# Three edits around the out-projection of a two-layer hybrid block: the order of the last attention head's copies, the order of the first products, and the place of the norm weight

## The chip, the cores and the metric

The kernel runs on one NeuronCore of one Trainium2 chip. The metric is device time in microseconds for one launch, lower is better. Engines are named as in the profile: PE is TensorE (PEld its weight loads), DVE is VectorE, ACT is ScalarE, POOL is GpSimd, SP is the engine that issues most transfers.

## What is computed

The input is x of 512 tokens by 1024 features; everything is float32, and there are two layers. Each layer has four mixers of 256 features each (a block-sparse attention "moba", a state-space scan "ssd", a matrix-memory recurrence "mlstm", a latent attention "mla"), whose outputs are joined and projected back; then a routed mixture of 16 experts follows. Cut to what matters:

```python
for l in range(2):
    h = rms_norm(x, norm_mix_g[l])
    proj = h @ w_in[l]
    y_a, y_b, y_c, y_d = moba(proj), ssd(proj), mlstm(proj), mla(proj)   # 512 x 256 each
    x = x + concatenate([y_a, y_b, y_c, y_d], -1) @ w_out[l]             # the out-projection
    h2 = rms_norm(x, norm_ffn_g[l])                                      # mean of squares, root, weight
    x = x + hier_moe(h2, ...)
return rms_norm(x, final_norm_g)
```

`rms_norm(x, g)` is `x * rsqrt(mean(x*x) + eps) * g`.

## The kernel before

Each layer is a block of the mixers (`mixers`), then blocks of the experts (`moe`), with a barrier of all engines between blocks. Inside `mixers` one list, written by `schedule()`, names the steps in order; every engine walks through the same list and runs its own part of each step, in that order. Engines meet through one counting semaphore each (`tensor.done`, `scalar.done`, `vector.done`, `gpsimd.done`): `then_inc(..., step(name))` marks a point, `wait_ge(..., at(name))` waits for it. A list order is therefore also the order of each engine's queue.

There are eight attention heads, four of moba and four of mla, and for a head `a`: `att_a` is the scores on PE and their row maxima on DVE; `att_e` the exponentials on ACT and, behind them, the reciprocal (L1042) and four scalings (L1047) of the probabilities on DVE; `att_b` the transposes of the probabilities on PE (three groups t0, t1, t2 in banks 5, 7, 5) and the copies of the result to `probT`, t0 and t2 on ACT, t1 as two copies on DVE (L1054, L1055); `att_c` the product with the values on PE, which waits for all three. The loop places `att_a` and `att_e` of the next head around `att_b` of the present one, and then the steps of `between`.

Those steps prepare the out-projection. `fin_c` (DVE, L1077) writes the normalised ssd and mlstm outputs, k-tiles 2 to 5 of `mixed`, as n0 to n3. Of the eight k-tiles, 0 to 3 are multiplied as a sum of three products of rounded operands: `out_high` and GpSimd split the weight into `out_hi` and `out_lo`, `out_split(j)` (DVE, L1066 and L1068) splits two k-tiles of `mixed` into `mixed_hi` and `mixed_lo`; `out_split(0)` takes the moba half, `out_split(1)` n0 and n1. K-tiles 4 to 7 are multiplied as plain float32, with the third part of `w_out` in `v_aug` and the fourth in `conv`; 6 and 7 are the mla outputs. `mixed_hi` and `mixed_lo` lie in the tiles `w_hi` and `w_lo`, `out_hi` and `out_lo` in `hT_hi` and `hT_lo`, and the profile shows them under those names.

`out` on PE runs over four token tiles i, two halves of 512 columns and eight k-tiles into bank 2i + half. On DVE it adds both banks to the residual `x_tm` (L1086, step x{i}); ACT squares and sums the tile (L219) and takes the root (L221, step rms{i}); DVE takes the reciprocal (L227) and writes `h_tm` in one instruction with the column and the weight row `g_row` (L232). The helper without a weight has L230 in its place; other norms of the kernel use it. All matrix products of the block go through one line, L431, and most copies of ACT through L684.

Of the kernel before, what the change touches and what calls it, by code (L numbers as in the profile page):

```python
# [20 lines left out]
ALU = mybir.AluOpType  # L21
# [3 lines left out]
P = 128  # L25
D = 1024
KD = D // P
T = 512
NT = T // P
# [93 lines left out]
def schedule():  # L123

    s = [("norm", None)]
    s += [("proj", "small"), ("gates_a", None), ("proj", "x0"), ("gates_b", None), ("proj", "x1"), ("gates_c", None)]
    s += [("silu", "x0"), ("proj", "B0"), ("silu", "x1"),
          ("proj", "B1"), ("silu", "B0"), ("proj", "C0"), ("silu", "B1"), ("gate_cols", None), ("proj", "C1"),
          ("silu", "C0"), ("xdt", None), ("split_rows", None), ("proj", "mq0"), ("silu", "C1"), ("proj", "mq1"), ("silu", "mq0"), ("proj", "mk0"),
          ("silu", "mq1"), ("proj", "mk1"), ("silu", "mk0")]  # L130
    fill = [("proj", "aq0"), ("proj", "aq1"), ("proj", "ak0"), ("proj", "ak1"), ("projT", "av0"), ("projT", "av1"),
            ("proj", "cq0"), ("proj", "cq1"), ("proj", "ckv"), ("proj", "z0"), ("proj", "z1"),
            ("proj", "mo0"), ("proj", "mo1")]
    for h in range(H):
        s += [("ssd_a", h)]
        s += [("projT", "mv0"), ("silu", "mk1"), ("projT", "mv1")] if h == 0 else [fill.pop(0)]
        s += [("ssd_b", h // 2)] if h % 2 else []
    for h in range(H):
        s += [("ml_a", h), fill.pop(0)] + ([fill.pop(0)] if h == 2 else [])
        s += [("ml_b", h)]  # L140

    heads = [(kind, h) for kind in ("moba", "mla") for h in range(H)]
    s += [("att_a", heads[0]), fill.pop(0), ("att_e", heads[0]), fill.pop(0)]
    between = {0: [fill.pop(0), ("mla_norm", None)], 1: [("mla_up", None)], 2: [fill.pop(0)], 3: [fill.pop(0), ("fin_a", None)],
               4: [("out_high", 0)], 5: [("fin_b", None), ("out_high", 1)], 6: [("fin_c", None), ("out_split", 0)], 7: [("out_split", 1)]}
    for n, head in enumerate(heads):
        following = heads[n + 1:n + 2]
        s += [("att_a", a) for a in following] + [("att_b", head)] + [("att_e", a) for a in following]
        s += between.get(n, []) + [("att_c", head)]
        if ("fin_b", None) in between.get(n, []):  # L150
            s += [("fin_ms", None)]
    s += [("out", None)]
    assert not fill
    return s
# [62 lines left out]
def root_mean_square(act, scalar, x, scratch, ms, eps, i):  # L217

    act.activation(scratch, x, ACT.Square, accum_out=ms[:, i:i + 1]).then_inc(scalar.done, scalar.step())  # L219
    act.wait_ge(scalar.done, scalar.n)  # L220
    act.activation(ms[:, NT + i:NT + i + 1], ms[:, i:i + 1], ACT.Sqrt, scale=1.0 / D, bias=eps[:, :]).then_inc(scalar.done, scalar.step(f"rms{i}"))  # L221


def normalise(dve, scalar, vector, x, out, ms, i, gain=None):

    dve.wait_ge(scalar.done, scalar.at(f"rms{i}"))
    dve.reciprocal(ms[:, 2 * NT + i:2 * NT + i + 1], ms[:, NT + i:NT + i + 1]).then_inc(vector.done, vector.step())  # L227
    dve.wait_ge(vector.done, vector.n)
    if gain is None:
        dve.tensor_scalar(out, x, ms[:, 2 * NT + i:2 * NT + i + 1], None, ALU.mult).then_inc(vector.done, vector.step(f"h{i}"))  # L230
    else:
        dve.scalar_tensor_tensor(out, x, ms[:, 2 * NT + i:2 * NT + i + 1], gain, ALU.mult, ALU.mult).then_inc(vector.done, vector.step(f"h{i}"))  # L232
# [70 lines left out]
def mixers(nc, A, known, seen, layer, bank, C, ident_bf, neg_bf, pick, cos_t, sin_t, rows1, rows2, par, pcol,  # L303
           arena, x_tm, h_tm, ms, eps):
    plan = schedule()
    with ExitStack() as ctx:
# [3 lines left out]
        tensor, scalar, vector, gpsimd = steps = engine_steps(nc, ctx, known, "mix")  # L310
# [14 lines left out]
        mixed = sb("mixed", [P, KD, T])  # L325
# [9 lines left out]
        conv = sb("conv", [P, 10, T])  # L335
# [4 lines left out]
        cols = sb("cols", [P, NT, P])  # L340
# [9 lines left out]
        g_row = qT[:, :, :].rearrange("p j t -> p (j t)")  # L350
# [13 lines left out]
        w_out_at = [ring[:, (NSL + j) % 2, :, :].rearrange("p k n -> p (k n)") for j in range(2)]  # L364
        w_out_at += [v_aug[:, :, :, :].rearrange("p i h d -> p (i h d)"), conv[:, 2:6, :].rearrange("p n t -> p (n t)")]
        w_out_in = [(slot_in[(NSL + j) % 2], 16 * ((NSL + j) // 2 + 1)) for j in range(2)] + [(slot_in[2], 16), (slot_in[3], 16)]
# [3 lines left out]
        out_hi, out_lo = (t[:, :, :].rearrange("p k t -> p (k t)").rearrange("p (k d) -> p k d", d=D) for t in (hT_hi, hT_lo))  # L370
        mixed_hi, mixed_lo = (t[:, :, :, :].rearrange("p a k n -> p (a k n)").rearrange("p (k t) -> p k t", t=T) for t in (w_hi, w_lo))
# [15 lines left out]
        with nc.Block() as block:  # L387
# [32 lines left out]
            def _(pe):  # L420
# [9 lines left out]
                def mm(out, lhsT, rhs, start, stop):  # L430
                    return pe.matmul(out, lhsT, rhs, start=start, stop=stop, skip_group_check=True)  # L431
# [215 lines left out]
                    fin_b(_, (2, 3))  # L647

                def out(_):
                    pe.wait_ge(vector.done, vector.at("n3"))  # L650
                    pe.wait_ge(vector.done, vector.at("mixed_lo1"))
                    pe.wait_ge(gpsimd.done, gpsimd.at("out_lo1"))
                    pe.wait_ge(scalar.done, scalar.at("att_y('moba', 1)"))
                    for arrived, count in w_out_in:
                        pe.wait_ge(arrived, count)
                    for i in range(NT):
                        claim(2 * i, vector, f"x{i}")
                        claim(2 * i + 1, vector, f"x{i}")
                        for half in range(2):
                            for k in range(KD):  # L660
                                if i + half == 0 and k == 6:
                                    pe.wait_ge(scalar.done, scalar.at("att_y('mla', 1)"))
                                at = (k % 2) * D + half * 512
                                out, tokens, cols = bank[2 * i + half][:, :], slice(i * P, (i + 1) * P), slice(half * 512, half * 512 + 512)
                                if k < KD // 2:
                                    mm(out, mixed_hi[:, k, tokens], out_hi[:, k, cols], k == 0, False)
                                    mm(out, mixed_hi[:, k, tokens], out_lo[:, k, cols], False, False)
                                    m = mm(out, mixed_lo[:, k, tokens], out_hi[:, k, cols], False, False)
                                else:
                                    m = mm(out, mixed[:, k, tokens], w_out_at[k // 2][:, at:at + 512], False, k == KD - 1)  # L670
                        m.then_inc(tensor.done, tensor.step(f"out{i}"))

                do = dict(norm=norm, proj=proj, projT=projT, gate_cols=gate_cols, xdt=xdt_, ssd_a=ssd_a, ssd_b=ssd_b,
# [1 line left out]
                          fin_b=fin_b, fin_ms=fin_ms, out=out)  # L675
# [5 lines left out]
            def _(act):  # L681
# [184 lines left out]
                def out(_):  # L866
                    for i in range(NT):
                        act.wait_ge(vector.done, vector.at(f"x{i}"))

                        root_mean_square(act, scalar, x_tm[:, i, :], h_tm[:, i, :], ms, eps, i)  # L870

                do = dict(norm=norm, proj=proj, projT=projT, gates_a=gates_a, gates_b=gates_b, gates_c=gates_c, silu=silu, gate_cols=gate_cols, ssd_a=ssd_a,
                          ml_a=ml_a, ml_b=ml_b, att_e=att_e, att_b=att_b, att_c=att_c, mla_norm=mla_norm, mla_up=mla_up,
# [6 lines left out]
            def _(dve):  # L880
# [182 lines left out]
                def out_split(j):  # L1063

                    dve.wait_ge(scalar.done, scalar.at("att_y('moba', 1)"))
                    dve.tensor_copy(mixed_hi[:, 2 * j:2 * j + 2, :], mixed[:, 2 * j:2 * j + 2, :]).then_inc(vector.done, vector.step())  # L1066
                    dve.wait_ge(vector.done, vector.n)
                    dve.tensor_tensor(mixed_lo[:, 2 * j:2 * j + 2, :], mixed[:, 2 * j:2 * j + 2, :], mixed_hi[:, 2 * j:2 * j + 2, :].bitcast(F32), ALU.subtract)\  # L1068
                        .then_inc(vector.done, vector.step(f"mixed_lo{j}"))
# [9 lines left out]
                def out(_):  # L1079
                    dve.wait_ge(x_again, 16)  # L1080
                    dve.wait_ge(gain_in, 16)
                    for i in range(NT):
                        dve.wait_ge(tensor.done, tensor.at(f"out{i}"))
                        for half in range(2):
                            part = x_tm[:, i, half * 512:(half + 1) * 512]
                            m = dve.tensor_tensor(part, part, bank[2 * i + half][:, :], ALU.add)  # L1086
                        m.then_inc(vector.done, vector.step(f"x{i}"))
                        normalise(dve, scalar, vector, x_tm[:, i, :], h_tm[:, i, :], ms, i, g_row)

                do = dict(norm=norm, proj=proj, gates_a=gates_a, gates_b=gates_b, gate_cols=gate_cols, xdt=xdt_, split_rows=split_rows, ssd_a=ssd_a, ssd_b=ssd_b,  # L1090
                          ml_a=ml_a, ml_b=ml_b, att_a=att_a, att_e=att_e, att_b=att_b, mla_norm=mla_norm, mla_up=mla_up,
                          fin_c=fin_c, out_high=out_high, out_split=out_split, out=out)
# [751 lines left out]
```

## Time and profile before

| | us |
|---|---|
| median of 3 runs | 1165.08 |
| lowest and highest | 1164.36, 1165.24 |
| the profiled execution, its own time | 1165.01 |
| its span, first to last instruction | 1163.3 |
| mean granted TensorE clock | 0.933 |

The profile is of one execution. Times in it are counted from the first instruction. A row of the timeline gives the start, the duration, the engine, the line, the operation, what is written and read, and in brackets the idle time before it and what ended that. Layer 0's mixers end near 356 us, layer 1's near 923 us.

### The profile page before, as it was taken

The page shows a single profiled execution, that of the slowest core. Times are in us where ns is not written, and L with a number is a line of the kernel's source. Part 1 is how long each engine was busy: PE and PEld are TensorE (multiplying, and loading weights), DVE is VectorE, ACT ScalarE, POOL GpSimd, SP SyncE. Part 2 cuts the span into 40 slices and gives each one's busy share as a digit, 9 for nine tenths or more (in the row PEclk, how much of TensorE's full clock was granted, in tenths as well). Part 3 has the DMA queues.
Part 4 walks back from the last instruction along what each step waited for, and adds up shares of the span by engine and source line. Part 5 has one row for each costly group of instructions (what it writes and reads, how often), then busy time and mean ns, then how long its engine had stood idle before and what let it go on. Part 6 is the DMA issues. An engine that isn't in the chain of part 4 may idle for free. (4 is left out here: it accounts for less than half of the span.)

```text
span 1163.3 us, 12020 instructions
## 1 busy us (share of the span) xinstructions
PE 990.1 (85%) x4264; PEld 683.3 (59%) x4265; DVE 647.5 (56%) x955; ACT 518.5 (45%) x886; POOL 248.8 (21%) x188
## 2 busy tenths in 40 slices
PE   2999999997895699999189999999979849999960
PEld 2787676554463566666077867665546526777630
DVE  5795245535313577776459824545451246777736
ACT  5536433636103365664264463354441126555622
POOL 1454223106000211110244331430410010111002
PEclk9999999999997699999689999999989869999985
DMA  5437111102107889994562720220030288999925
GB/s 191 173 101 262 40 55 70 72 1 76 52 1 280 330 314 412 416 417 182 181 223 77 248 109 19 73 89 21 1 127 0 77 331 325 410 407 412 369 74 217
DMA packets 50782, 210.42 MB, mean 181 GB/s; under 512 B 4256, under 2 KB 18848, under 8 KB 34336
## 3 DMA queue, kind: packets, MB, share of 16 engines
q1 hardware_dynamic: 43808, 184.45, 41.2%
q0 software_dynamic: 6912, 25.17, 5.9%
q8 instruction: 36, 0.59, 0.2%
q14 instruction: 26, 0.21, 0.1%
HBM read 171.85 MB, written 37.75 MB: 180 GB/s over the span
## 5 line engine op out<-in xcount | busy, mean ns | idle before, releaser
L1511 DVE TENSOR_TENSOR gu_lo<-w_gu,gu_hi 128x2048 fp32r<-128x2048 f32 x64 | 146.5, 2291 | 89.0 <-ACT gu_hi L1383 89.0
L1108 POOL TENSOR_TENSOR w_lo<-ring,w_hi 128x512 fp32r<-128x512 f32 x104 | 140.0, 1357 | 240.3 <-ACT w_hi L684 240.3
L431 PE MATMUL bank<-hT_hi,w_hi 128*128 128x512 f32 x416 | 171.1, 411 | 10.1 <-ACT conv L684 5.5
L431 PE MATMUL bank<-hT_hi,w_lo 128*128 128x512 f32 x416 | 162.7, 391 | 0.0
L431 PE MATMUL bank<-hT_lo,w_hi 128*128 128x512 f32 x416 | 162.6, 391 | 0.0
L1383 ACT ACTIVATE gu_hi<-w_gu 128x2048 fp32r<-128x2048 f32 x64 | 122.3, 1913 | 76.8 <-PE bank L1280 76.8
L1280 PE MATMUL bank<-w_down,hidT 128*128 128x512 f32 x256 | 115.4, 593 | 1.5 <-ACT hidT L1408 1.5
L1280 PE MATMUL bank<-gu_hi,xT_hi 128*128 128x512 f32 x256 | 105.8, 413 | 6.4 <-DVE xT_lo L1516 6.4
L1271 POOL DMA_INDIRECT xe<-h,idx x32 | 41.8, 1306 | 298.2 <-DVE ye L1578 214.6
L1280 PE MATMUL bank<-gu_lo,xT_hi 128*128 128x512 f32 x256 | 102.6, 401 | 0.0
L1280 PE MATMUL bank<-gu_hi,xT_lo 128*128 128x512 f32 x256 | 102.4, 400 | 0.0
L431 PEld LDWEIGHTS bank<-hT_hi,w_hi 128*128 128x128 f32 x416 | 78.5, 189 | 33.2 <-issue 8.0
L431 PEld LDWEIGHTS bank<-hT_lo,w_hi 128*128 128x128 f32 x416 | 78.5, 189 | 18.3 <-issue 3.3
L431 PEld LDWEIGHTS bank<-hT_hi,w_lo 128*128 128x128 f32 x416 | 78.4, 188 | 16.8
L431 PE MATMUL bank<-arena 128*64 128x512 f32 (+3 forms) x192 | 66.3, 487 | 13.7 <-DVE arena L1055 10.3
L219 ACT ACTIVATE arena<-arena 128x1024 f32<-128x1024 f32 x20 | 21.1, 1055 | 124.8 <-DVE arena L1086 89.1
L684 ACT ACTIVATE w_hi<-ring 128x512 fp32r<-128x512 f32 x104 | 63.7, 626 | 26.3 <-PE bank L431 23.2
L1280 PEld LDWEIGHTS bank<-w_down,hidT 128*128 128x128 f32 x256 | 46.3, 190 | 48.0 <-issue 45.9
L900 DVE SCALAR_TENSOR_TENSOR conv<-raw,par,conv 128x512 f32<-128x512 f32 x60 | 67.5, 1125 | 2.1
L1280 PEld LDWEIGHTS bank<-gu_hi,xT_hi 128*128 128x128 f32 x256 | 49.8, 195 | 17.7 <-DVE xT_lo L1516 8.2
L684 ACT ACTIVATE arena<-bank 128x256 f32<-128x256 f32 (+2 forms) x60 | 30.2, 510 | 64.1 <-PE bank L583 52.6
L431 PEld LDWEIGHTS bank<-arena 128*64 128x64 f32 (+1 forms) x192 | 28.1, 166 | 50.2 <-issue 44.1
(245 smaller groups left out, 1649.6 us busy)
## 6 DMA issues: line engine op xcount, KB each, us to landing
w_gu<-in_w_moe SPq DMA_DIRECT2D x64, 1024.0 KB, 11.5
w_down<-in_w_moe SPq DMA_DIRECT2D x32, 1024.0 KB, 8.0
ring<-in_w_in SPq DMA_DIRECT2D x24, 1024.0 KB, 4.9
y<-ye SPq DMA_DIRECT2D x32, 512.0 KB, 7.0
y<-zeros SPq DMA_DIRECT2D x2, 5120.0 KB, 20.6
residual<-arena SPq DMA_DIRECT2D x2, 2048.0 KB, 12.0
ring<-in_w_out SPq DMA_DIRECT2D x4, 1024.0 KB, 4.9
arena<-residual SPq DMA_DIRECT2D x2, 2048.0 KB, 7.9
```

What stands on the lines that cost most here:

```text
L219: act.activation(scratch, x, ACT.Square, accum_out=ms[:, i:i + 1]).then_inc(scalar.done, scalar.step())
L431: return pe.matmul(out, lhsT, rhs, start=start, stop=stop, skip_group_check=True)
L684: act.activation(out, src, func, **kw).then_inc(scalar.done, scalar.step(name))
L900: ins = dve.scalar_tensor_tensor(cv[name], src(j), pcol("conv_w", 4 * n + j), cv[name], ALU.mult, ALU.add)
L1108: pool.tensor_tensor(w_lo[:, n % 2, HALF[part], :], ring[:, slot % 2, HALF[part], at:at + P], w_hi[:, n % 2, HALF[part], :].bitcast(F32), ...
L1271: pool.indirect_dma_start(xe[:, at, :], None, A["h2"], bass.IndirectOffsetOnAxis(ap=idx1[:, at:at + 1], axis=0)).then_inc(xe_in[at], 16)
L1280: return pe.matmul(out, lhsT, rhs, start=start, stop=stop, skip_group_check=True)
L1383: act.activation(w_hi[:, part, :], w_gu[:, e % GU_AHEAD, part, :], ACT.Copy).then_inc(scalar.done, scalar.step(f"w_hi{part}{e}"))
L1511: tt(w_lo[:, part, :], w_gu[:, e % GU_AHEAD, part, :], w_hi[:, part, :].bitcast(F32), ALU.subtract).then_inc(vector.done, vector.step(f"w_ ...
```

## The change

`out_split(0)` moves from behind the last head's scalings and `fin_c` to behind the copies of the head before (ahead of `att_e` of the last head). `fin_c` moves from ahead of the last head's `att_b` to behind it. `out_split(1)` stays behind `fin_c` and now waits for n1, which lies directly ahead of it. On PE the out-projection waits first only for n3 and the third part of `w_out`, runs the k-tiles 4 and 5 of the token tiles 0 and 1, both halves, and then waits for the rest and goes on; the products are the same ones. The norm multiplies the tile by the weight row in an instruction of its own, between the adds and the reciprocal, and the final one multiplies by the column alone; the squares' unused output goes to `conv` instead of `h_tm`.

```diff
     between = {0: [fill.pop(0), ("mla_norm", None)], 1: [("mla_up", None)], 2: [fill.pop(0)], 3: [fill.pop(0), ("fin_a", None)],
-               4: [("out_high", 0)], 5: [("fin_b", None), ("out_high", 1)], 6: [("fin_c", None), ("out_split", 0)], 7: [("out_split", 1)]}
+               4: [("out_high", 0)], 5: [("fin_b", None), ("out_high", 1)], 7: [("fin_c", None), ("out_split", 1)]}
     for n, head in enumerate(heads):
         following = heads[n + 1:n + 2]
-        s += [("att_a", a) for a in following] + [("att_b", head)] + [("att_e", a) for a in following]
+        s += [("att_a", a) for a in following] + [("att_b", head)] + ([("out_split", 0)] if n == 6 else []) + [("att_e", a) for a in following]
         s += between.get(n, []) + [("att_c", head)]
...
                 def out(_):
+                    def product(i, half, k, first):
+                        at = (k % 2) * D + half * 512
+                        out, tokens, cols = bank[2 * i + half][:, :], slice(i * P, (i + 1) * P), slice(half * 512, half * 512 + 512)
+                        if k < KD // 2:
+                            mm(out, mixed_hi[:, k, tokens], out_hi[:, k, cols], first, False)
+                            mm(out, mixed_hi[:, k, tokens], out_lo[:, k, cols], False, False)
+                            return mm(out, mixed_lo[:, k, tokens], out_hi[:, k, cols], False, False)
+                        return mm(out, mixed[:, k, tokens], w_out_at[k // 2][:, at:at + 512], first, k == KD - 1)
+
                     pe.wait_ge(vector.done, vector.at("n3"))
-                    pe.wait_ge(vector.done, vector.at("mixed_lo1"))
-                    pe.wait_ge(gpsimd.done, gpsimd.at("out_lo1"))
-                    pe.wait_ge(scalar.done, scalar.at("att_y('moba', 1)"))
-                    for arrived, count in w_out_in:
-                        pe.wait_ge(arrived, count)
-                    for i in range(NT):
+                    pe.wait_ge(*w_out_in[2])
+                    for i in range(2):
                         claim(2 * i, vector, f"x{i}")
                         claim(2 * i + 1, vector, f"x{i}")
                         for half in range(2):
-                            for k in range(KD):
+                            for k in (4, 5):
+                                product(i, half, k, k == 4)
+                    pe.wait_ge(vector.done, vector.at("mixed_lo1"))
+                    pe.wait_ge(gpsimd.done, gpsimd.at("out_lo1"))
+                    for n in (0, 1, 3):
+                        pe.wait_ge(*w_out_in[n])
+                    for i in range(NT):
+                        if i >= 2:
+                            claim(2 * i, vector, f"x{i}")
+                            claim(2 * i + 1, vector, f"x{i}")
+                        for half in range(2):
+                            for k in (0, 1, 2, 3, 6, 7) if i < 2 else range(KD):
                                 if i + half == 0 and k == 6:
                                     pe.wait_ge(scalar.done, scalar.at("att_y('mla', 1)"))
...
+                                m = product(i, half, k, i >= 2 and k == 0)
                         m.then_inc(tensor.done, tensor.step(f"out{i}"))
...
-                        root_mean_square(act, scalar, x_tm[:, i, :], h_tm[:, i, :], ms, eps, i)
+                        root_mean_square(act, scalar, x_tm[:, i, :], conv[:, 0:2, :].rearrange("p n t -> p (n t)"), ms, eps, i)
...
                 def out_split(j):
 
                     dve.wait_ge(scalar.done, scalar.at("att_y('moba', 1)"))
+                    if j:
+                        dve.wait_ge(vector.done, vector.at("n1"))
...
                         m.then_inc(vector.done, vector.step(f"x{i}"))
-                        normalise(dve, scalar, vector, x_tm[:, i, :], h_tm[:, i, :], ms, i, g_row)
+                        dve.wait_ge(vector.done, vector.n)
+                        dve.tensor_tensor(h_tm[:, i, :], x_tm[:, i, :], g_row, ALU.mult).then_inc(vector.done, vector.step())
+                        normalise(dve, scalar, vector, h_tm[:, i, :], h_tm[:, i, :], ms, i)
```

## Rows read from the trace of the kernel before

**Rows 1.** The page: the span, and the busy time of each engine.

```profile
span 1163.3 us, 12020 instructions
PE 990.1 (85%) x4264; PEld 683.3 (59%) x4265; DVE 647.5 (56%) x955; ACT 518.5 (45%) x886; POOL 248.8 (21%) x188
```

**Rows 2.** The timeline of layer 0, VectorE around the last head.

```profile
291.36 0.18 DVE L1042 RECIPROCAL mx<-mx 128x4 f32<-128x4 f32 x1 [2.75 <-ACT tri L838]
...
292.77 2.73 DVE L1077 SCALAR_TENSOR_TENSOR mixed<-conv,par,rs 128x512 f32<-128x512 f32 x4
...
295.42 0.69 DVE L1066 CAST w_hi<-mixed 128x1024 fp32r<-128x1024 f32 x1
296.14 1.22 DVE L1068 TENSOR_TENSOR w_lo<-mixed,w_hi 128x1024 fp32r<-128x1024 f32 x1
297.28 0.55 DVE L1054 COPY arena<-bank 128x384 f32<-128x384 f32 x1
297.75 0.28 DVE L1055 COPY arena<-bank 128x128 f32<-128x128 f32 x1
```

**Rows 3.** The same timeline, TensorE and ScalarE, from the head before to the opening.

```profile
288.91 0.38 ACT L684 ACTIVATE arena<-bank 128x256 f32<-128x256 f32 x1 [0.53 <-PE bank L583]
...
289.55 2.34 PE L431 MATMUL bank<-arena 128*64 128x512 f32 x8 [0.68 <-ACT arena L684]
...
292.21 1.06 PE L583 MATMUL bank<-const,tri 128*128 128x128 f32 x8 [0.32 <-DVE tri L1047]
...
294.06 0.38 ACT L684 ACTIVATE arena<-bank 128x256 f32<-128x256 f32 x1 [0.53 <-PE bank L583]
...
298.13 3.74 PE L431 MATMUL bank<-arena 128*64 128x512 f32 x8 [4.11 <-DVE arena L1055]
...
301.80 0.50 PE L431 MATMUL bank<-hT_hi,w_hi 128*128 128x512 f32 x1
```

**Rows 4.** The timeline of layer 1, the same stretch.

```profile
858.03 0.18 DVE L1042 RECIPROCAL mx<-mx 128x4 f32<-128x4 f32 x1 [2.76 <-ACT tri L838]
...
859.55 1.65 PE L583 MATMUL bank<-const,tri 128*128 128x128 f32 x8
...
861.89 0.38 ACT L684 ACTIVATE arena<-bank 128x256 f32<-128x256 f32 x1 [0.53 <-PE bank L583]
...
864.80 3.71 PE L431 MATMUL bank<-arena 128*64 128x512 f32 x8 [2.94 <-DVE arena L1055]
...
868.44 0.50 PE L431 MATMUL bank<-hT_hi,w_hi 128*128 128x512 f32 x1
```

**Rows 5.** Windows: length, busy time by engine, granted clock, DMA share, GB/s.

```profile
289.00:291.00 2.00, 1.45 (x4) 0.60 (x5) 0.00 (x0) 2.00 (x8) 0.00 (x0) 1.00 1.03 416
...
298.00:300.00 2.00, 1.87 (x3) 0.65 (x4) 1.85 (x3) 0.00 (x0) 0.00 (x0) 0.50 0.00 0
306.00:348.00 42.00, 42.00 (x139) 25.95 (x138) 8.20 (x12) 5.62 (x10) 0.00 (x0) 1.00 0.00 0
...
858.00:860.00 2.00, 2.00 (x7) 1.14 (x6) 1.94 (x6) 0.00 (x0) 0.00 (x0) 0.50 1.02 420
```

**Rows 6.** The timeline of layer 0, the last tile of the out-projection.

```profile
352.77 1.06 ACT L219 ACTIVATE arena<-arena 128x1024 f32<-128x1024 f32 x1 [10.86 <-DVE arena L1086]
...
353.95 0.29 ACT L221 ACTIVATE ms<-ms,eps 128x1 f32<-128x1 f32 x1
...
354.47 1.28 DVE L232 SCALAR_TENSOR_TENSOR arena<-arena,ms,qT 128x1024 f32<-128x1024 f32 x1
...
356.88 0.43 SPq L1233 DMA_DIRECT2D h<-arena  x1
```

**Rows 7.** The same timeline, one weight load of a plain float32 product.

```profile
350.39 0.19 PEld L431 LDWEIGHTS bank<-conv,mixed 128*128 128x128 f32 x1 [0.24 <-issue]
```

**Rows 8.** The line of the late weight transfers: first and last issue.

```profile
L412 SPq DMA_DIRECT2D v_aug<-in_w_out x2: 328/380/432, 213.7 to 780.7; - x2
```

**Rows 9.** The line of the final product without a weight: duration in ns.

```profile
L230 DVE TENSOR_SCALAR arena<-arena,ms x12: 752/753/754, 12.0 to 1150.0; 128x1024 f32<-128x1024 f32 x12
```

More of the change, by code:

```diff
@@ L659, in out @@
                         for half in range(2):
-                            for k in range(KD):
+                            for k in (4, 5):
[10 more added lines that the diff above has]
+                            for k in (0, 1, 2, 3, 6, 7) if i < 2 else range(KD):
                                 if i + half == 0 and k == 6:
                                     pe.wait_ge(scalar.done, scalar.at("att_y('mla', 1)"))
[L663 to L670, printed above, removed]
+                                m = product(i, half, k, i >= 2 and k == 0)
                         m.then_inc(tensor.done, tensor.step(f"out{i}"))
```

## The prediction

> **What bounds the kernel now.** I read the page first, then the timeline of the stretch that the diff touches, once in each layer, then the granted clock of that stretch, and last the single lines whose price the sum needs. The page says that TensorE is busy 85% of the span [rows 1]. That average is no answer by itself: what counts is which wait ends last at the place that is edited.
>
> The place is the last attention head, ('mla', 3), and the out-projection behind it. In layer 0 VectorE finishes the copies of the head before and is then idle for 2.75 us, from 288.61 to 291.36, when ScalarE's exponentials release the reciprocal of the last head [rows 2]. After the four scalings VectorE goes on with `fin_c` (292.77, 2.73 us) and `out_split(0)` (295.42 and 296.14), and only then comes to the two copies of the last head, which end at 298.03 [rows 2]. TensorE had filled their bank at 293.27 (292.21 + 1.06); ScalarE had copied its own share by 294.44 (294.06 + 0.38) [rows 3]. The row of the last `att_c` names what it waited for: 4.11 us of idle, released by VectorE's copy at L1055 [rows 3]. It then takes 3.74 us, and the out-projection opens right behind it at 301.80 and keeps TensorE busy to the end of the stage [rows 3, 5]. So a VectorE queue order, not TensorE, sets when the out-projection opens, and each microsecond taken from that opening is a microsecond of the span.
>
> Layer 1 has the same queue: the reciprocal at 858.03, the last `att_c` at 864.80 after 2.94 us of idle, the opening at 868.44 [rows 4]. From reciprocal to opening it is 10.44 us in layer 0 and 10.41 in layer 1, since the VectorE chain between is the same.
>
> The clock matters for the length of the last `att_c`. In layer 0 the granted clock is 1.00 for the head before (eight products in 2.34 us) and 0.50 for the last one (3.74 us), after the idle gap [rows 3, 5]; these are the two levels 2.4 and 1.2 GHz. In layer 1 it has also fallen once before, in 858 to 860, so that the transposes of the last head take 1.65 us and end at 861.20 where layer 0 needs 1.06 [rows 3 to 5]. That earlier fall followed the same kind of short gaps after which layer 0 kept 1.00.
>
> The second place is the end of the out-projection. ScalarE squares the last tile at 352.77, as soon as VectorE's last adds release it, and its root ends at 354.24 (353.95 + 0.29); VectorE then takes its reciprocal and one instruction of 1.28 us that multiplies by the reciprocal and by the weight row [rows 6]. The next stage's first transfer, the store of h2, waits for it, at 356.88 [rows 6].
>
> **`out_split(0)` ahead of the last scalings.** It costs 0.69 + 1.22 us, 1.94 with the gap between the two [rows 2]. Its input is the moba half, finished long before. It now starts at about 288.63 and ends at about 290.57, 0.79 us before the reciprocal is released at 291.36. I cost it at nothing: the cover is VectorE's idle 2.75 us [rows 2]; layer 1 shows 2.76 there [rows 4]. Without that cover it would push the scalings, and all behind them, by up to 1.94 us in each layer.
>
> **The last head's copies ahead of `fin_c`.** VectorE is free at 292.77 and the bank is full at 293.27. The two copies took 0.75 us (297.28 to 298.03) [rows 2], so they end at 294.02 instead of 298.03. Now ScalarE's copy is later, at 294.44; from such an end to the first product of `att_c` took 0.26 us for the head before (288.91 + 0.38 to 289.55) [rows 3], so `att_c` starts at 294.70 instead of 298.13. TensorE's idle is then about 0.7 us instead of 4.11. For the length of `att_c` the bounds are 2.34 and 3.74 us [rows 3]; I take 2.34 in both layers, because the nearest row, the head before it with an idle of 0.68 us just ahead, ran so. It ends at 297.04.
>
> **What is late next.** The opening needs `n3`, the last result of `fin_c`: 294.02 + 2.73 = 296.75 [rows 2], 0.3 us before `att_c` is done, so the two arrive nearly together and `att_c` still decides. The opening stands at 297.05 instead of 301.80: 4.75 us gained in layer 0. In layer 1 the transposes end at 861.20 and ScalarE's copy at 862.27 (861.89 + 0.38) [rows 4]; `att_c` starts at 862.53 and ends at 864.87, `n3` is there at 861.20 + 0.75 + 2.73 = 864.68, and the opening comes at 864.90 instead of 868.44: 3.54 us.
>
> **The opening with plain float32 products.** Nothing is added: eight of the 64 (half, k) products come first and the same number is missing later; both kinds keep their operands. One plain product is two records, 0.43 us apart (a weight load of 0.19 behind 0.24 of idle) [rows 7], so the opening lasts 8 x 0.86 = 6.9 us. It needs the third part of `w_out`, issued at 213.7, 83 us ahead [rows 8], and banks 0 to 3, whose last readers ran before the reciprocal. What it buys is cover for `out_split(1)`: that runs 296.75 to 298.7 now, and the split products need it only at 303.9. Without the opening they would wait some 1.7 us in each layer. All other arrivals (`out_lo1`, the rest of `w_out`) are needed at 303.9, later than the old opening at 301.80, and there they were in time. The wait on `n1` in `out_split(1)` stands behind `n3` in VectorE's order and costs nothing; behind it in the queue are only the adds of tile 0, 15 us later. Tile 0 is finished later than now, tile 3 at the same distance from the opening, and only tile 3 sets the end.
>
> **The weight ahead of the root.** Each tile gets one more VectorE instruction of 1.22 us (a two-tensor operation of 128x1024, as in `out_split`) [rows 2] and its final 1.28 us [rows 6] become a product with one column, 0.75 us by the row of the same helper without a weight [rows 9]. For the last tile the new instruction runs from 352.77 to 353.99, beside ScalarE, 0.25 us before the root ends at 354.24. Saved: 1.28 - 0.75 = 0.53 us a layer. If it did not fit beside ScalarE, at worst its whole 1.22 us would follow, a loss of 0.69; a gain beyond 0.53 is excluded, as the root's end does not move. I take 0.53, since the rows show 0.25 us to spare. The scratch of the squares only changes its address.
>
> **The sum.** 4.75 + 3.54 + 2 x 0.53 = 9.35 us. The profiled execution took 1165.01 us (span 1163.3 [rows 1]); the median of the three runs is 1165.08, so the same sum serves both: 1165.0 - 9.35 = 1155.7 us. Everything behind is released by the end of the stage and moves along.
>
> The unknown is the clock. If layer 1 does not fall early, it gains what layer 0 does: 2 x 4.75 + 1.06 = 10.56, 1154.5 us. If both layers fall early as layer 1 does now, it is 2 x 3.54 + 1.06 = 8.14, 1156.9 us. With the half microsecond by which the runs differ, the forecast's own range is 1154.0 to 1157.4.
>
> On this the Trainium skill has a rule, "TensorE: Matmul & The Clock Gate", section "What's actually happening": the clock is throttled by default and recent activity releases it, and what watches the activity runs freely, not from the kernel's start. By that rule layer 0 and layer 1 can trade places from one execution to the next; the sum would then be anywhere between 1154.5 and 1156.9 rather than one number. The trace agrees so far: the same gaps left 1.00 in one layer and 0.50 in the other [rows 5].
>
> **The rivals.** *The clock stays low over the last `att_c`* although the gap is shut. For it: it fell in layer 1 after short gaps [rows 5]. Against it: TensorE is busier than now all through this stretch. Price 1.40 us a layer (3.74 - 2.34): 1158.5. If the opening pays the same once more, 1161.3. Chance 0.12.
>
> *The moved split does not fit* and pushes the reciprocal by up to 1.94 us a layer: 1155.7 + 3.9 = 1159.6. Against it stand 0.79 us to spare in both layers. Chance 0.03.
>
> *The change does not reach the end*: the expert stage is not released by this path, and half or more is given back: 1160.3 or later. Against it: the transfers of that stage are issued only after the last product with the weight [rows 6]. Chance 0.05.
>
> *Slower than before*: the out-projection, opened early, runs at 1.2 GHz for long. Each microsecond of it at the low level does half a microsecond's work, so the gain of 9.35 is gone when the low level lasts 9.4 us in each layer from the opening on; at 15 us a layer the time is 1170.7. For it: the opening now follows a stretch with gaps. Against it: the granted clock is 1.00 from 306 to 348 in the projection as it is [rows 5], and the new opening has no gaps. Chance 0.04.
>
> **How the numbers follow.** The forecast has 0.76, the rivals 0.12, 0.03, 0.05 and 0.04. The range 1153.9 to 1158.6 holds the forecast and the nearer half of the first rival, some 0.8. About 0.2% (2.3 us) is what a measurement of this kernel can tell from no change. Faster by more: the forecast, the first two rivals and part of the third, 0.93; within it 0.04; slower 0.03.
>
> **What would show it.** Right: the last `att_c` is released by ScalarE's copy and not by VectorE, starts some 3.3 us after the reciprocal, and takes 2.3 us; the out-projection opens with the `v_aug` products 5.7 us after the reciprocal in layer 0 (10.4 now), 5.7 to 6.9 in layer 1; `out_split(0)` stands in VectorE's gap before the reciprocal; no wait between the opening and the split products; the last tile ends in 0.75 us behind the root. Wrong: a granted clock of 0.50 over `att_c` or the opening, a wait on `n3` well after `att_c`, a late reciprocal, or an expert stage that is longer than now.

## The result, and the profile after

| | median us | lowest to highest | runs | ratio to the runs of before beside it |
|---|---|---|---|---|
| before | 1164.72 | 1162.9 to 1166.67 | 6 | |
| changed | 1154.03 | 1150.7 to 1157.57 | 6 | 0.9905 [0.9888, 0.9922] |

The brackets behind a ratio are its 95% interval. Faster by 11.1 us by the ratio, where 9.35 was forecast (a ratio of 0.992). The forecast of 1155.7 us is 1.7 above the median, which lies 0.1 us inside the low end of the range; taken by the ratio from the 1164.72 beside it, the time is 1153.7, just below that end. The profiled execution took 1150.7 us, the shortest of the six; its page:

```profile
span 1149.0 us, 12028 instructions
PE 978.7 (85%) x4264; PEld 674.6 (59%) x4265; DVE 654.0 (57%) x963; ACT 518.8 (45%) x886; POOL 246.6 (21%) x188
```

TensorE's share is unchanged, 85%, though its stretch lost its longest gap: the share does not show the change; the timeline does. Layer 0 of the changed kernel, answering to [rows 2, 3] (`out_split` is now L1077 and L1079, the reciprocal L1051, the copies L1063 and L1064, `fin_c` L1088, ScalarE's copies L693):

```profile
288.14 0.68 DVE L1077 CAST w_hi<-mixed 128x1024 fp32r<-128x1024 f32 x1
288.86 1.23 DVE L1079 TENSOR_TENSOR w_lo<-mixed,w_hi 128x1024 fp32r<-128x1024 f32 x1
...
290.97 0.18 DVE L1051 RECIPROCAL mx<-mx 128x4 f32<-128x4 f32 x1 [0.89 <-ACT tri L847]
...
292.99 0.56 DVE L1063 COPY arena<-bank 128x384 f32<-128x384 f32 x1 [0.53 <-PE bank L583]
...
293.47 0.28 DVE L1064 COPY arena<-bank 128x128 f32<-128x128 f32 x1
293.67 2.73 DVE L1088 SCALAR_TENSOR_TENSOR mixed<-conv,par,rs 128x512 f32<-128x512 f32 x4
293.67 0.38 ACT L693 ACTIVATE arena<-bank 128x256 f32<-128x256 f32 x1 [0.53 <-PE bank L583]
...
294.20 2.34 PE L431 MATMUL bank<-arena 128*64 128x512 f32 x8 [0.57 <-ACT arena L693]
...
296.47 0.30 PEld L431 LDWEIGHTS bank<-v_aug,mixed 128*128 128x128 f32 x2 [0.17 <-DVE mixed L1088]
296.47 7.13 PE L431 MATMUL bank<-v_aug,mixed 128*128 128x512 f32 x16
...
297.03 1.23 DVE L1079 TENSOR_TENSOR w_lo<-mixed,w_hi 128x1024 fp32r<-128x1024 f32 x1
...
303.04 0.79 PE L431 MATMUL bank<-hT_hi,w_hi 128*128 128x512 f32 x1
```

The first split sits in VectorE's idle gap and leaves 0.89 us of the 2.75 [rows 2]. The bracket of the last `att_c` has changed from 4.11 us behind VectorE's copy [rows 3] to 0.57 behind ScalarE's. The opening comes 5.50 us after the reciprocal instead of 10.44, is dense (16 records, until the split products at 303.04), and the second split ends at 298.26 under it. Layer 1, answering to [rows 4]:

```profile
850.96 0.18 DVE L1051 RECIPROCAL mx<-mx 128x4 f32<-128x4 f32 x1 [0.89 <-ACT tri L847]
...
851.80 1.07 PE L583 MATMUL bank<-const,tri 128*128 128x128 f32 x8 [0.32 <-DVE tri L1056]
...
854.18 2.34 PE L431 MATMUL bank<-arena 128*64 128x512 f32 x8 [0.56 <-ACT arena L693]
...
856.45 7.13 PE L431 MATMUL bank<-v_aug,mixed 128*128 128x512 f32 x16
```

It is the same as layer 0: opening 5.49 us after the reciprocal, transposes in 1.07 us where before had 1.65. The clock had not fallen ahead of the head this time. The windows, answering to [rows 5], show 1.00 over the last `att_c` and the projection:

```profile
295.00:297.00 2.00, 2.00 (x8) 0.98 (x7) 2.00 (x4) 0.42 (x1) 0.00 (x0) 1.00 0.00 0
300.00:344.00 44.00, 44.00 (x149) 27.75 (x148) 10.28 (x15) 5.62 (x10) 0.00 (x0) 1.00 0.00 0
```

The end of layer 0's stage, answering to [rows 6]:

```profile
347.60 1.06 ACT L219 ACTIVATE conv<-arena 128x1024 f32<-128x1024 f32 x1 [10.86 <-DVE arena L1097]
347.60 1.22 DVE L1100 TENSOR_TENSOR arena<-arena,qT 128x1024 f32<-128x1024 f32 x1
...
348.78 0.29 ACT L221 ACTIVATE ms<-ms,eps 128x1 f32<-128x1 f32 x1
349.11 0.16 DVE L227 RECIPROCAL ms<-ms 128x1 f32<-128x1 f32 x1 [0.28 <-ACT ms L221]
349.31 0.75 DVE L230 TENSOR_SCALAR arena<-arena,ms 128x1024 f32<-128x1024 f32 x1
...
351.19 0.43 SPq L1246 DMA_DIRECT2D h<-arena  x1
```

From the squares to the store it is 3.59 us, 4.11 before [rows 6]: 0.52 less. The weight's product ends at 348.82, ScalarE's root at 349.07.

Where the difference of the two profiled spans, 14.3 us, lies is best seen from three marks: the reciprocal of the last head (R) and the store of h2 (S), in each layer. Their distances in every profile of this study are below, in us. The two columns R to S hold the edited work, but for the moved split and the products of the last experiment, which lie ahead of R inside idle gaps; the other three columns are called unedited:

| profile | start to R | R to S, layer 0 | S to R | R to S, layer 1 | S to end | the three unedited together |
|---|---|---|---|---|---|---|
| before | 291.4 | 65.52 | 501.2 | 65.49 | 239.8 | 1032.3 |
| before, again | 293.8 | 66.28 | 498.6 | 65.57 | 239.7 | 1032.1 |
| changed | 291.0 | 60.22 | 499.8 | 60.19 | 237.9 | 1028.6 |
| changed, again | 295.2 | 61.37 | 499.7 | 60.21 | 238.0 | 1032.9 |
| changed, third | 292.5 | 61.45 | 502.1 | 61.30 | 238.4 | 1032.9 |
| order alone | 292.3 | 65.34 | 501.3 | 62.46 | 239.4 | 1032.9 |
| first split alone | 293.3 | 62.25 | 499.0 | 62.27 | 239.4 | 1031.8 |
| without the norm's part | 292.0 | 60.74 | 502.0 | 61.87 | 238.5 | 1032.5 |
| norm's part alone | 292.0 | 66.27 | 498.8 | 65.42 | 239.2 | 1030.0 |
| norm's part, again | 291.7 | 64.97 | 500.4 | 65.61 | 237.4 | 1029.4 |
| gap filled | 292.3 | 64.16 | 498.5 | 64.12 | 238.0 | 1028.8 |
| products in the wait | 292.0 | 59.61 | 500.9 | 59.61 | 237.9 | 1030.8 |
| gaps before filled | 290.9 | 60.19 | 499.3 | 60.21 | 238.5 | 1028.7 |
| the same, again | 293.3 | 60.21 | 501.3 | 60.21 | 237.7 | 1032.3 |

Between the first profiles of the two kernels the edited stretches give 10.6 us (5.30 each); the other 3.7 us are the unedited stretches, which vary by as much: what lies ahead of the first R takes 290.9 to 295.2; the three profiles of the one changed kernel alone have 291.0 to 295.2.

### The profile page after: what moved, and what is told of

It is laid out like the page before. It is cut to its first block and busy times, and to the rows that moved or that the text cites. A ratio compares the mean times of both kernels' runs of the same rounds, so it can differ in the third digit from the quotient of the medians.

```text
span 1149.0 us, 12028 instructions
## 1 busy us (share of the span) xinstructions
PE 978.7 (85%) x4264; PEld 674.6 (59%) x4265; DVE 654.0 (57%) x963; ACT 518.8 (45%) x886; POOL 246.6 (21%) x188
## 5 line engine op out<-in xcount | busy, mean ns | idle before, releaser
L693 ACT ACTIVATE w_hi<-ring 128x512 fp32r<-128x512 f32 x104 | 63.8, 627 | 26.4 <-PE bank L431 23.9
L431 PE MATMUL bank<-arena 128*64 128x512 f32 (+3 forms) x192 | 62.4, 465 | 7.8 <-DVE arena L1064 3.3
L693 ACT ACTIVATE arena<-bank 128x256 f32<-128x256 f32 (+2 forms) x60 | 30.2, 510 | 60.7 <-PE bank L583 50.0
L1293 PEld LDWEIGHTS bank<-gu_hi,xT_lo 128*128 128x128 f32 x256 | 48.8, 191 | 10.8
L1293 PEld LDWEIGHTS bank<-gu_lo,xT_hi 128*128 128x128 f32 x256 | 49.1, 192 | 9.3
## 6 DMA issues: line engine op xcount, KB each, us to landing
w_gu<-in_w_moe SPq DMA_DIRECT2D x64, 1024.0 KB, 11.1
```

Source lines behind the costliest of these rows:

```text
L693: act.activation(out, src, func, **kw).then_inc(scalar.done, scalar.step(name))
```

## The experiments

Several profiles show an *early fall* of the clock: the granted clock goes from 1.00 to about 0.50 (2.4 to 1.2 GHz) over the `att_c` of the head before, ahead of R, and that `att_c` takes 3.4 to 4.0 us instead of 2.34.

**Order alone**: the list of the changed kernel and the wait on n1, with the projection and the norm of before.

```diff
+               7: [("fin_c", None), ("out_split", 1)]}
+        s += ... + [("att_b", head)] + ([("out_split", 0)] if n == 6 else []) + ...
```

> The order of the list alone; the out-projection and the norm stay as before. Distances are counted from the last head's reciprocal (R); before, the projection opens 10.4 us behind it in both layers. Queue theory (VectorE's order holds the last att_c): att_c starts 3.3 us and ends 5.5 us behind R, as in the changed kernel, but the opening then waits for mixed_lo1, which ends about 7.3 us behind R; it opens at R + 7.4, a gain of 3.0 us a layer, 6 us in all (ratio 0.995). Clock theory (most of the gain is the last att_c and the opening leaving 1.2 GHz): TensorE has an idle gap again, ahead of the opening, and the projection's first products run at the low level, so that 1.4 us a layer or less is left, under 3 us in all (ratio 0.9975 or more).

Measured: ratio 0.9946 [0.9930, 0.9961], 6.3 us. The timeline, R and the last `att_c` of layer 0, and the openings of both layers:

```profile
292.28 0.18 DVE L1042 RECIPROCAL mx<-mx 128x4 f32<-128x4 f32 x1 [0.90 <-ACT tri L838]
...
296.64 2.34 PE L431 MATMUL bank<-arena 128*64 128x512 f32 x8 [0.56 <-ACT arena L684]
...
300.92 0.47 PE L431 MATMUL bank<-hT_hi,w_hi 128*128 128x512 f32 x1 [1.94 <-DVE w_lo L1070]
...
866.25 0.47 PE L431 MATMUL bank<-hT_hi,w_hi 128*128 128x512 f32 x1 [1.82 <-DVE w_lo L1070]
```

The stall behind the last head became one in front of the projection, on the second split, 1.8 to 1.9 us, as the queue theory has it. Layer 1 opened 7.38 us behind its R (858.87) and gained 3.0 us. In layer 0 the clock had fallen early, and it fell again in the projection's opening:

```profile
303.00:305.00 2.00, 2.00 (x7) 1.52 (x6) 0.00 (x0) 0.00 (x0) 0.00 (x0) 0.50 0.00 0
```

That left layer 0 with 65.34 from R to S, hardly a gain in this execution. So the clock theory's case does occur, in one layer of two here.

**Without the norm's part**: the changed kernel with L232 and the old scratch put back.

```diff
-                        dve.tensor_tensor(h_tm[:, i, :], x_tm[:, i, :], g_row, ALU.mult)...
-                        normalise(dve, scalar, vector, h_tm[:, i, :], h_tm[:, i, :], ms, i)
+                        normalise(dve, scalar, vector, x_tm[:, i, :], h_tm[:, i, :], ms, i, g_row)
```

> Order and opening, without the norm's part. From R to the store of h2 it is 65.5 us before and 60.2 in the changed kernel. Both layers alike: opening at R + 5.5, from R to the store 60.7 us in each layer, 9.8 us gained in all (ratio 0.9915). If the second layer keeps an early fall of the clock, as the prediction's sum has it: opening at R + 5.5 in layer 0 and R + 6.9 in layer 1, 8.3 us in all (ratio 0.993).

Measured: 0.9906 [0.9884, 0.9927], not to be told from the whole change. Layer 0 opened at R + 5.49. Layer 1 had an early fall:

```profile
852.90 3.83 PE L431 MATMUL bank<-arena 128*64 128x512 f32 x8 [0.68 <-ACT arena L693]
854.71 0.18 DVE L1051 RECIPROCAL mx<-mx 128x4 f32<-128x4 f32 x1 [0.89 <-ACT tri L847]
...
856.66 1.09 PE L583 MATMUL bank<-const,tri 128*128 128x128 f32 x8
...
859.06 2.34 PE L431 MATMUL bank<-arena 128*64 128x512 f32 x8 [0.56 <-ACT arena L693]
```

The `att_c` of the head before took 3.83 us instead of 2.34 and held back the transposes of the last one; the opening came at R + 6.62 (predicted 6.87 for such a layer), and R to S was 1.13 us longer than in layer 0. The last `att_c` ran at the full level again.

**The norm's part alone**, on the kernel before, with the squares' output in `conv`.

```diff
-                        normalise(dve, scalar, vector, x_tm[:, i, :], h_tm[:, i, :], ms, i, g_row)
+                        dve.tensor_tensor(h_tm[:, i, :], x_tm[:, i, :], g_row, ALU.mult)...
+                        normalise(dve, scalar, vector, h_tm[:, i, :], h_tm[:, i, :], ms, i)
```

> The norm's part alone, all else as before. By the sum: from the root of the last tile to the store 0.53 us less in each layer, 1.06 us in all (ratio 0.9991). If the new instruction does not fit beside ScalarE: no gain or up to 1.4 us lost. It keeps the old order, so it is also a second look at the old stretch: whether the clock falls early in layer 1 again, and whether R to the opening is 10.4 us with or without that fall.

> The norm's part alone once more; the first time the ratio was 0.9979 (2.4 us) where the rows account for 1.06. If the rest was the spread of the unedited stretches: between 0.998 and 1.000 this time, and from the last adds to the store 0.53 us less again. If the norm's part does more than the rows show: 0.998 or less again, and some stretch outside the projection's end must be shorter in this profile too.

Measured: 0.9979 [0.9969, 0.9989] and 0.9978 [0.9962, 0.9994]: 2.4 and 2.6 us, where the rows give 1.06. From the opening to S layer 1 has 54.6 us (867.90 to 922.46) instead of 55.1 (868.44 to 923.52). The other 1.4 us are not found in an edited stretch: the unedited ones are at 1030.0 and 1029.4. By the sign that the second expectation gave (0.998 or less again, and a shorter stretch elsewhere) the part does more than the rows show. Against it, the unedited stretches are no lower here than in other profiles, and the whole change is no faster with this part than without it. Which of the two holds stays open. As a second look at the old order, R to the last `att_c` is 6.76 or 6.77 us in all four layers. The clock fell early in layer 0 both times, in layer 1 neither time:

```profile
291.96 0.18 DVE L1042 RECIPROCAL mx<-mx 128x4 f32<-128x4 f32 x1 [2.75 <-ACT tri L838]
...
298.73 4.50 PE L431 MATMUL bank<-arena 128*64 128x512 f32 x8 [2.80 <-DVE arena L1055]
...
303.16 0.80 PE L431 MATMUL bank<-hT_hi,w_hi 128*128 128x512 f32 x1
```

Here the low level lasted over the whole `att_c` (4.50 us), and the opening came at R + 11.20: the stretch of before is not constant either.

**The first split alone**, with the wait on n1.

```diff
+               6: [("fin_c", None)], 7: [("out_split", 1)]}
+        s += ... + [("att_b", head)] + ([("out_split", 0)] if n == 6 else []) + ...
```

> Only out_split(0) moves ahead of the last scalings; fin_c stays ahead of the last copies. Queue theory: VectorE's copies end 1.9 us earlier than before, the last att_c starts at R + 4.85 instead of R + 6.8 and the projection opens at R + 7.2 to 8.6 (the first if att_c runs at the full clock), mixed_lo1 being ready at R + 6.9: 1.9 us a layer without and 3.3 with the clock's part, 3.8 to 6.6 us in all. Clock theory: TensorE's gap is 2.2 us instead of 4.1 and the clock stays up, so the larger figure. If the moved split did not fit into VectorE's gap, R itself would be later by up to 1.9 us and the gain near nothing.

Measured: 0.9950 [0.9936, 0.9963], 5.8 us; R to S 62.25 and 62.27. Layer 1:

```profile
854.60 0.18 DVE L1042 RECIPROCAL mx<-mx 128x4 f32<-128x4 f32 x1 [0.89 <-ACT tri L838]
...
859.50 2.34 PE L431 MATMUL bank<-arena 128*64 128x512 f32 x8 [2.24 <-DVE arena L1055]
...
861.77 0.50 PE L431 MATMUL bank<-hT_hi,w_hi 128*128 128x512 f32 x1
```

One move in the list gives more than half of the gain: 1.9 us of stall (R + 4.90 instead of 6.77) and 1.4 of the clock, since the gap left (2.24 us; 0.96 in layer 0, where the clock had fallen early) left the last `att_c` at 2.34 us in both layers. Both theories had this figure, so the run prices the move and does not choose between them.

**The clock by itself**: before, with three products of constants whose result nobody reads in TensorE's gap.

```diff
+                    if a == ("mla", 3):
+                        claim(1, scalar, "ln3")
+                        for _ in range(3):
+                            mm(bank[1][:, :], C["ident"], const[:, 0:4, :].rearrange("p n t -> p (n t)"), True, True)
```

> The kernel before with three unneeded float32 products of constants into a bank that is free, just ahead of the last att_c, 2.6 us inside TensorE's idle gap (2.9 to 4.1 us); VectorE's order is untouched, so this prices the clock alone. If the fall of the clock comes from the gap: the last att_c starts at R + 6.8 as before but takes 2.34 us instead of 3.7 to 4.5; the projection opens at R + 9.1, 1.3 us or more earlier a layer, 2.6 us in all. If the clock falls at that place anyway, nothing changes.

Measured: 0.9975 [0.9957, 0.9993], 2.9 us. Layer 0:

```profile
292.29 0.18 DVE L1046 RECIPROCAL mx<-mx 128x4 f32<-128x4 f32 x1 [2.75 <-ACT tri L842]
...
294.79 2.74 PE L431 MATMUL bank<-const 128*128 128x512 f32 x6
...
299.06 2.34 PE L431 MATMUL bank<-arena 128*64 128x512 f32 x8 [1.52 <-issue]
...
301.32 0.50 PE L431 MATMUL bank<-hT_hi,w_hi 128*128 128x512 f32 x1
```

The last `att_c` starts at R + 6.77 as ever, but takes 2.34 us, and the projection opens at R + 9.03. So of the 4.9 us a layer some 3.5 are stall and 1.4 the clock that the stall cost (up to 2.2 where the kernel before opens at R + 11.20).

**More products into the wait**: the changed kernel with six split products moved from the projection to ahead of the last `att_c`.

```diff
+                    if a == ("mla", 3):
+                        pe.wait_ge(vector.done, vector.at("mixed_lo0"))
+                        pe.wait_ge(gpsimd.done, gpsimd.at("out_lo0"))
+                        pe.wait_ge(*w_out_in[0])
+                        claim(0, vector, "x0")
+                        for k in (0, 1):
+                            product(0, 0, k, k == 0)
...
```

> The changed kernel with six split products (k-tiles 0 and 1 of tile 0, first half), which have all they need, moved ahead of the last att_c into the 0.56 us in which TensorE still waits for ScalarE's copy. They take 1.37 us, so att_c starts some 0.8 us later and the projection has 1.37 us less to do: from R to the store 59.7 instead of 60.2 us a layer, 1.1 us in all, below what the timing can tell. If the later att_c costs more than the products save (its copy feeds k-tile 7), R to the store is 60.2 or more.

Measured: R to S 59.61 in both layers, 0.6 us less than the changed kernel in a layer without an early fall. The time, 0.9934 [0.9917, 0.9951], is if anything the worse one beside the changed kernel's 0.9923 of the same batch, and can't tell the two apart: 1.2 us are below the spread. By the edited stretches it is the better version, by the time that is not shown.

**The same kernels again.**

> The changed kernel, unaltered, profiled and timed once more. If the gain is that of the edited stretches (from R to the store of h2: 65.5 us before, 60.2 in a layer without an early fall of the clock, 61.4 to 61.9 in a layer with one): 8.3 to 10.6 us in all, 1154.1 to 1156.4, with the three unedited stretches together 1030 to 1033 us as in the other profiles. If the changed kernel also shortens what is not edited, as its first profile has it (1028.6 against 1032.3): those stretches are near 1028.6 again and the time is near 1151.

> The kernel before, unaltered, profiled and timed once more, for how much one execution differs from the next. If the early fall of the clock ahead of the last head belongs to chance: it may stand in layer 0, in layer 1, in both or in none this time, while R to the last att_c stays 6.77 us in both layers. If it belongs to layer 1: it stands there again. The ratio should be 1.000 within its interval.

> The changed kernel a third time. By the stretches (65.4 to 66.3 us before, 60.2 without and 61.4 with an early fall of the clock) the gain is 8 to 11.5 us, ratio 0.990 to 0.993, and the early fall stands in at most one or two of the layers, by chance. If the first measurement's 0.9905 was the true size: 0.9905 again. If the prediction's sum was: 0.992.

Measured: changed 0.9923 [0.9897, 0.9949] (median 1155.23), then 0.9909 [0.9886, 0.9931] (1154.87); before 1.0003 [0.9991, 1.0016]. The mean of the three ratios of the changed kernel is 0.9912, 10.2 us of 1165. The clock fell early in layer 0 of the second profile and in both layers of the third; in the repeated kernel before in neither. Layer 0 of the second, with the granted clock (0.51) of the early fall in the first line:

```profile
293.00:295.00 2.00, 1.64 (x2) 0.52 (x3) 1.25 (x2) 2.00 (x9) 0.00 (x0) 0.51 1.02 420
...
293.36 3.86 PE L431 MATMUL bank<-arena 128*64 128x512 f32 x8 [0.67 <-ACT arena L693]
295.18 0.18 DVE L1051 RECIPROCAL mx<-mx 128x4 f32<-128x4 f32 x1 [0.89 <-ACT tri L847]
...
297.16 1.09 PE L583 MATMUL bank<-const,tri 128*128 128x128 f32 x8
...
299.56 2.34 PE L431 MATMUL bank<-arena 128*64 128x512 f32 x8 [0.56 <-ACT arena L693]
```

The opening is at R + 6.65, and R to S 61.37 instead of 60.21 in layer 1 of the same execution. The fall belongs to chance, not to layer 1: it stood in 9 of the 24 layers of the twelve profiles that leave the gaps of the head before as they are.

**Those gaps filled**: the changed kernel with two products of constants, whose result nobody reads, in the head before.

```diff
+                        if n == 2 and a == ("mla", 2):
+                            claim(1, scalar, "ln3")
+                            mm(bank[1][:, :], C["ident"], const[:, 0:4, :].rearrange("p n t -> p (n t)"), True, True)
...
+                    if a == ("mla", 2):
+                        mm(bank[1][:, 0:256], C["ident"], const[:, 0:2, :].rearrange("p n t -> p (n t)"), True, True)
```

> The changed kernel with two unneeded float32 products of constants into a free bank, in the two idle gaps of the head before (0.86 us inside 1.54, 0.43 inside 0.67). If those gaps cause the early fall of the clock (6 of 20 layers so far): no early fall in either layer, 60.2 us from R to the store in both, on average some 0.7 us less than the changed kernel, not to be seen in the time. If the fall has another cause: it stands in some layers as before, 61.4 us there.

> The same kernel with the filled gaps a second time, for two more layers: the same expectations; four layers without an early fall where 3 in 10 had one would still come by chance 1 time in 4, so one with a fall tells more than four without.

Measured: 0.9920 [0.9895, 0.9944] and 0.9903 [0.9880, 0.9925]; R to S 60.19 to 60.21 in all four layers, no early fall. At 9 in 24 four layers without one come by chance about 1 time in 7, so this speaks for the gaps as the cause and does not prove it. The time does not show the difference, as expected.

## Where the prediction held, and the step that failed

*The mechanism* held. VectorE's order was the stall: in all six layers of the changed kernel's three profiles ScalarE released the last `att_c`, which took 2.34 us. It started 3.22 or 3.23 us behind R in the three layers without an early fall (3.34 forecast) and 4.32 to 4.49 in the three with one (4.50 forecast for such a layer). The moved split fitted with 0.89 us to spare (0.79 forecast). The opening covered the second split; without it the wait was 1.82 and 1.94 us (1.7 forecast). The norm's part saved 0.52 us on the path (0.53).

*What decides the opening* was `att_c`, as forecast, with `n3` just ahead of it. The row of the first weight load does name `fin_c` (L1088), behind 0.17 us of idle. But with the first split alone, where `fin_c` was long done, the load stands behind the same 0.17 us:

```profile
861.77 0.19 PEld L431 LDWEIGHTS bank<-hT_hi,w_hi 128*128 128x128 f32 x1 [0.17 <-issue]
```

In both kernels the projection opens 2.27 us after the start of `att_c` (294.20 to 296.47, and 859.50 to 861.77), so no wait on `n3` can be seen. The opening stood at 5.50 us behind R, not 5.69: `att_c` started 0.11 us earlier than forecast, and the forecast had 2.35 us from its start to the opening. So layer 0 gained 4.94 us there instead of 4.75.

*A small term put at nothing*: from the opening to the squares of the last tile it is 51.13 us (296.47 to 347.60), 50.97 before (301.80 to 352.77) [rows 3, 6]. The projection that opens with plain products is 0.16 us longer; why was not looked into. The 5.30 us of layer 0 are 4.94 + 0.52 - 0.16.

*The step that failed is layer 1's term of 3.54 us*; it measured 4.92 in the profiled execution (10.41 to 5.49). The prediction carried the early fall of the clock from the one profile of before into layer 1 of the changed kernel. The price of such a fall was right (1.21 us forecast, 1.13 and 1.16 measured between the two layers of one execution), its place was not: it differs from one execution to the next. The prediction said that layers may trade places and had 10.56 us for the case without a fall, which is the case that this execution took (10.6 by the edited stretches), but its single number stood on the other.

*The low end of the range* failed with it: 1153.9 lies 0.6 us below the case without a fall, 1154.5, as the spread was taken from three runs within 0.9 us. The six runs of the changed kernel differ by 6.9 us, all 18 by 9.0 (1150.7 to 1159.74), and the unedited stretches alone by 4.3 (1028.6 to 1032.9). How much of the first 11.1 us belongs to layer 1 and how much to this spread, the six times do not show, as only one of them was profiled.

*Over all three profiles* of the changed kernel an early fall stood in three of six layers, the one in two that the sum had. What the sum lacks on average lies in the kernel before: it took 10.44 and 10.41 us from R to the opening from one profile, and the eight profiled layers with the old order have 10.41 to 11.20, 10.75 on average, as the last `att_c` there takes 3.71 to 4.50 us. By the edited stretches of the two profiles of before (mean of four layers 65.72) and the three of the changed kernel (mean of six 60.79) the gain is 2 x 4.93 = 9.9 us, beside 10.2 by the ratios.

*The rivals*: no low clock over the last `att_c` or the opening was found in a profile of the changed kernel. It was found when the opening was left out (order alone, layer 0); that is one layer of two, one with an early fall, so that the opening prevents it is argued and not shown. The expert stages did not give the gain back: from S to R the changed kernel has 499.7 to 502.1 us beside 498.6 and 501.2 before, and from S to the end 237.9 to 238.4 beside 239.7 and 239.8.

## What to carry to other kernels

Where an engine's row names the copy of another engine as its releaser and that engine was busy with work that nobody needs yet, move the work into the idle time that the same queue has earlier: one move in the list gave more than half of the gain. A stall on TensorE can cost twice, once as a wait and once as the clock behind it (the old stall cost 1.4 us or more of clock a layer, the 2.24 us left by the first split none), so price both. A clock level seen once in one of two equal stretches need not be a property of the stretch (the three profiles of the changed kernel had it in no layer, one and both): put it into the range with both outcomes, and take the spread of the time from many runs.

## What was not expected of the hardware

With gaps of 0.68 and 1.54 us ahead of them, the same eight products of the head before took 2.34 us in 15 of 24 layers and 3.38 to 4.01 us, at a granted clock of about 0.50, in 9; both outcomes stood in executions of one program. Behind a gap of 4.11 us the last `att_c` took 3.74 to 4.50 us in five layers, and behind one of 2.24 us it took 2.34, in one layer.
